# State-space scan: the differences of running sums move from ScalarE to GpSimd, four heads to an operation

### What is the reference?

```
dt = softplus(dt + dt_bias);  a = -exp(a_log)
xbar, la = xs * dt, dt * a                     # per token and head
a_cs = cumsum(la)                              # running sum within a chunk
decay[l, s] = exp(a_cs[l] - a_cs[s])  for s <= l, else 0      # per head, 128 x 128
y_diag = ((C B^T) * decay) @ xbar              # within the chunk
y_off  = C @ (state carried from the chunk before) * exp(a_cs)
y = y_diag + y_off + d_skip * xs
y = rmsnorm_per_group(y * silu(z)) * norm_g ;  x = x + y @ w_out
```

### What does the change do?

GpSimd gets a new function `gaps(n)`: one 128 x 512 subtraction that forms the differences of the running sums of all four heads into `m_buf`, with the heads' own sums (`cum_col`) broadcast along the columns. ScalarE's `step_exp` then waits for that (`sd_diff`), clips all 512 columns in one Relu in place, and takes the Exp as before. The waits that ScalarE had (rows, `sd_y`) move to GpSimd.

```diff
+        sd_diff = sem("sd_diff")
...
+            def gaps(n):
+
+                g, t = n // 2, n % 2
+                heads = "p (h n) -> p h n"
+                at = SSM_HEADS * t + PER_GROUP * g
+                pool.wait_ge(row_full[t], 16 * (g + 1))
+                if n == 0:
+                    pool.wait_ge(cum_neg, 2)
+                    pool.wait_ge(sx_silu, 16)
+                if n >= 2:
+                    pool.wait_ge(sd_y, n - 1)
+                pool.tensor_tensor(m_buf[t].rearrange(heads, h=PER_GROUP),
+                                   cum_col[:, at:at + PER_GROUP].unsqueeze(2).broadcast_to([P, PER_GROUP, P]),
+                                   row_buf[t].rearrange(heads, h=PER_GROUP), ALU.subtract).then_inc(sd_diff, 1)
...
                     for n in range(4):
+                        gaps(n)
                         skipped(n)
...
                         for n in range(2 * g + 4, min(2 * g + 6, 2 * GROUPS)):
+                            gaps(n)
                             skipped(n)
...
                 def step_exp(n):
                     g, t = n // 2, n % 2
-                    act.wait_ge(row_full[t], 16 * (g + 1))
-                    if n == 0:
-                        act.wait_ge(sx_silu, 16)
-                    if n >= 2:
-                        act.wait_ge(sd_y, n - 1)
-                    for r in range(PER_GROUP):
-                        h = PER_GROUP * g + r
-                        rs = slice(r * P, (r + 1) * P)
-                        i = act.activation(m_buf[t][:, rs], row_buf[t][:, rs], ACT.Relu, scale=-1.0,
-                                           bias=cum_col[:, SSM_HEADS * t + h:SSM_HEADS * t + h + 1])
-                    i.then_inc(sd_gap, 1)
+                    act.wait_ge(sd_diff, n + 1)
+                    act.activation(m_buf[t], m_buf[t], ACT.Relu).then_inc(sd_gap, 1)
                     act.wait_ge(sd_gap, n + 1)
                     act.activation(m_buf[t], m_buf[t], ACT.Exp, scale=-1.0).then_inc(sd_exp, 1)
```

### What did one profiled run look like?

One profiled execution on the slowest core, in us unless ns is written; L12 is line 12 of the kernel. 1 busy time (PEld: TensorE's weight loads), 2 busy tenths in 40 slices (PEclk: granted clock), 3 DMA queues, 4 the chain that ended last, 5 costly groups with the idle time before them and its releaser, 6 DMA issues.

```text
span 2071.5 us, 27708 instructions
## 1 busy us (share of the span) xinstructions
PE 2036.9 (98%) x10169; PEld 1710.3 (83%) x10169; DVE 1409.5 (68%) x1541; ACT 1199.5 (58%) x1386; POOL 95.5 (5%) x140
## 2 busy tenths in 40 slices
PE   9999999999999999998999999999999999999999
PEld 9988887778888888886888877888888899788887
DVE  6655457688898998988554675554544579785554
ACT  4454458677777877776444565444444465875442
POOL 1010002000000000010100110000000000220000
PEclk9999999999999999999999999999999999999999
DMA  8555444389999999998555444555555455445551
GB/s 306 185 188 186 176 139 146 127 302 367 362 382 372 364 378 353 377 387 322 203 183 185 180 143 158 188 182 184 182 185 192 151 166 194 163 153 186 192 190 41
DMA packets 68272, 467.19 MB, mean 226 GB/s; under 512 B 7776, under 2 KB 8176, under 8 KB 13520
## 3 DMA queue, kind: packets, MB, share of 16 engines
q1 hardware_dynamic: 63616, 455.24, 59.2%
q10 hardware_dynamic: 3536, 8.10, 1.3%
q0 software_dynamic: 1024, 2.56, 0.5%
HBM read 461.11 MB, written 4.75 MB: 225 GB/s over the span
## 4 chain that ended last, share of the span: by engine, by line
PE 86%; DVE 5%; ACT 4%; issue 2%; DMA 2%; DVEq 1%; ACTq 0%; POOL 0%; SPq 0%; POOLq 0%
PE gu L2161 15%; PE gu L2163 15%; PE gu L2162 15%; PE acc L2161 9%; PE acc L2163 9%; PE acc L2162 9%; DVE wlo L1314 2%; PE acc L2257 2%; PE acc L2259 2%; PE acc L2258 2%; ACT whi L714 1%; PE tp L2271 1%; PE tp L2190 1%; PE acc L2707 1%; DMA big<-y_rows,back_row 1%
## 5 line engine op out<-in xcount | busy, mean ns | idle before, releaser
L1314 DVE TENSOR_TENSOR wlo<-raw,whi 128x2048 fp32r<-128x2048 f32 (+2 forms) x435 | 986.4, 2271 | 358.1 <-ACT whi L714 357.2
L714 ACT ACTIVATE whi<-raw 128x2048 fp32r<-128x2048 f32 (+1 forms) x436 | 827.3, 1899 | 214.5 <-PE acc L2163 165.0
L2161 PE MATMUL gu<-whi,actA_hi 128*128 128x512 f32 (+1 forms) x1448 | 575.4, 397 | 2.0 <-DVE actA_lo L1335 1.5
L2163 PE MATMUL gu<-whi,actA_lo 128*128 128x512 f32 (+1 forms) x1448 | 564.2, 390 | 0.0
L2162 PE MATMUL gu<-wlo,actA_hi 128*128 128x512 f32 (+1 forms) x1448 | 563.2, 389 | 0.0
L2163 PEld LDWEIGHTS gu<-whi,actA_lo 128*128 128x128 f32 x1448 | 271.9, 188 | 57.7
L2161 PEld LDWEIGHTS gu<-whi,actA_hi 128*128 128x128 f32 x1448 | 272.3, 188 | 57.2 <-issue 5.0
L2162 PEld LDWEIGHTS gu<-wlo,actA_hi 128*128 128x128 f32 x1448 | 272.6, 188 | 52.1
L2161 PE MATMUL acc<-whi,hT_hi 128*128 128x512 f32 x656 | 256.2, 391 | 3.4 <-DVE wlo L1314 3.4
L2163 PE MATMUL acc<-whi,hT_lo 128*128 128x512 f32 x656 | 255.6, 390 | 0.0
L2162 PE MATMUL acc<-wlo,hT_hi 128*128 128x512 f32 x656 | 255.3, 389 | 0.0
(11 more groups left out here) (446 smaller groups left out, 2252.9 us busy)
## 6 DMA issues: line engine op xcount, KB each, us to landing
raw<-in_slabs SPq DMA_DIRECT2D x427, 1024.0 KB, 4.9
y_rows<-big ACTq DMA_DIRECT2D x7, 512.0 KB, 6.0
raw<-in_slabs SPq DMA_DIRECT2D x4, 576.0 KB, 3.7
hT_hi<-cum_rows ACTq DMA_DIRECT2D x8, 256.0 KB, 3.4
hT_lo<-cum_rows ACTq DMA_DIRECT2D x8, 256.0 KB, 4.7
raw<-in_slabs SPq DMA_DIRECT2D x2, 768.0 KB, 4.1
raw<-in_slabs SPq DMA_DIRECT2D x2, 640.0 KB, 3.8
x<-in_x SPq DMA_DIRECT2D x2, 512.0 KB, 4.3
```

The source lines that it names most:

```text
L714: act.activation(whi[:, n0 % SPLIT, 0:w], raw[:, n0 % RAW, 0:w], ACT.Copy).then_inc(slab_hi, 1)
L1314: dve.tensor_tensor(wlo[:, n0 % SPLIT, 0:w], raw[:, n0 % RAW, 0:w], whi[:, n0 % SPLIT, 0:w].bitcast(F32), ALU.subtract).then_inc(slab_spli ...
L2161: pe.matmul(o, xh, wh, start=start, stop=False)
L2163: return pe.matmul(o, xl, wh, start=False, stop=stop)
```

### What were the times without the change?

| what | value |
|---|---|
| runs | 2072.07 us median (2071.81 to 2073.89) |
| profiled execution | 2073.28 us, its span 2071.5 us |
| TensorE busy | 2036.9 us, 98% of the span |
| VectorE, ScalarE, GpSimd busy | 1409.5, 1199.5, 95.5 us |
| granted TensorE clock | 0.999 of full speed |
| the scan's stretch, 1770 to 1860 us | TensorE busy 84.67, VectorE 74.74, ScalarE 75.80, GpSimd 23.62 of 90 us |

### What was predicted before the run?

In the scan TensorE, VectorE and ScalarE, 83% to 94% busy, wait for each other in turn. Six groups at 1.1 us plus 0.5 for the first steps make +7.1 us: median 2079 us, range 2071 to 2085.

### What happened to the run time?

Change in run time: +0.4%.

The changed kernel takes 2080.11 us, the median of 6 runs (2078.97 to 2082.48), against 2071.68 for the kernel before on the same chip (6 runs, 2070.62 to 2073.89). The ratio is 1.004 with an interval of 1.003 to 1.005. The forecast was 2079.0 us in a range of 2071 to 2085. The profiled execution took 2079.87 us.

The account below looks back on a forecast made before the run.

Parts of the forecast that it names:

- the sum of +7.1 us: Whole program: six groups of the scan at 1.1 us each plus 0.5 us for the first four steps.
- ScalarE relieved: Scan: one Relu replaces four, saving 0.64 us a step, 10.2 in all; the clock feels at most 5.3 us.
- ScalarE's account: Two scan steps: ScalarE's work plus wait, 11.2 us; group lengthens 0.2 to 1.9 us, middle 1.1 taken.
- The subtraction: GpSimd's 128 x 512 subtraction in each scan step: 1.17 us, between bounds of 0.92 and 1.24.
- The wait: Even steps 4 to 14: ScalarE stands about 3.2 us each behind GpSimd's mean, power and subtraction.
- the 12 to 20: Sign: ScalarE's idle time before the new Relu sums to 12 to 20 us, mostly at even steps from 4.
- although ScalarE waits: Sign of being wrong: the group of two scan steps stays at 11.0 us although ScalarE waits.
- The lock: Scan: each subtraction can shut VectorE out about 1.03 us, 16.5 in all; not added to ScalarE's figure.
- above 2.3 us: Sign: VectorE's slab subtractions in the scan should show lengths above 2.3 us.
- TensorE's second product: Scan: TensorE's second product, with VectorE's mask product and slab subtractions, waits for what stands behind ScalarE's waiting Relu.
- GpSimd hides: Rival, even steps: subtraction ready before ScalarE's Relu, 0.64 us a step gained; -3 us, 2069 us, chance 0.10.
- The lock rules: Rival: GpSimd's subtractions caught behind slab subtractions more often, or take longer; +14 or more, about 2086 us, chance 0.11.

Follow-up runs that it names:

- the order: Changed kernel, whole, with GpSimd's subtraction of each even step from 4 on put ahead of the older group's mean and power: 2075.15 us, ratio 1.0015.
- the run for the wait: Changed kernel with the subtraction cut to 4 columns into a spare tile; the Relu reads the rows but still waits for GpSimd: 2071.09 us, ratio 0.9996.
- the run for the lock: Kernel before with one 512-column Relu on the rows, plus sixteen 128 x 512 GpSimd subtractions into a spare buffer nobody waits for: 2076.03 us, ratio 1.0023.
- the runs without GpSimd's reading: Kernel before with one 512-column Relu on the rows, GpSimd given nothing new (2066.73 us) or two memsets a step (2067.75 us).
- the three kernels that use it: Changed kernel in better order, GpSimd subtracting and clipping 128-column heads: all four 2082.73 us, two 2070.82, one 2069.12; ScalarE clips the rest.
- the later five: The changed kernel run once more, unchanged, in one set with two kernels sharing heads between GpSimd and ScalarE: 2080.8 us, ratio 1.0042.

### Why was the prediction right, and which terms were not?

The time was right to 1.1 us, the side and the place too. The terms behind it were not: the sum of +7.1 us was put down whole to ScalarE's waiting, which by the runs comes to about nothing once its saving is counted, and it left out the lock, which brings 9.3. That the total came out so near is luck.

- **ScalarE relieved.** The Relu takes 0.628 us (0.63 foreseen). The sentence "at most the 5.3 us" bounds it rightly; in the sum it is only a part of ScalarE's account (2 x 0.64 us a group). It is worth 4.9 us, nearly all of the bound.
- **The subtraction.** 1.03 us undisturbed, where 1.17 was taken between 0.92 and 1.24. The slope from the smaller products was the better guide. The longer ones, up to 2.02 us, were caught behind VectorE.
- **The wait.** 14.4 us in front of the Relu, within the 12 to 20. Seven waits make it up: 0.72, 0.80, 3.94, 2.73, 2.38 and 0.97 us at steps 2, 3, 4, 8, 10 and 12, and 2.86 at step 13. Steps 6 and 14 had none. So the six even steps stood 10.0 / 6 = 1.7 us each, not 3.2. The term of 7.1 us has the saving in it already, so it stands against saving and wait together: -4.9 + 4.4 = -0.5 us with the wait alone, 0.0 with the 4.9 of the order. In the run for the wait the sign that the prediction names for being wrong came true: the time stays as it was "although ScalarE waits". The middle between the account's two ends, 1.1 us a group, is what failed; its lower end, 0.2, was nearer. (A slip in the rows behind it is harmless: mean and power of group 3 took 1.38 us before, not 1.03, and the average is 2.2 us instead of 2.1.) The wait at an odd step came another way: its subtraction stood 3.96 us for TensorE's products two steps back, which were late themselves.
- **The lock, the step that failed.** "This bears the same figure out from the other side, and I don't add it to the first; the same delays would be counted twice." The runs show that they add: 9.3 us for the lock without a wait, 4.4 for the wait without a lock. Its upper size, 16.5 us, was nearly twice too large for an account, since 9.1 us of it showed up on VectorE in the run for the lock and some 6 in the changed kernel; in the run for the lock, what did show up reached the time in full. A wait term about 7 us too large and a lock of 9.3 us at nothing nearly cancelled: the total was right for wrong reasons.
- **Where the lock bites.** Slab subtractions "above 2.3 us" were announced. They have 2.309 us on average, as before (2.304); it is the mask product that grew, from 692 to 904 ns (two rows of the changed kernel, then two of before). When a slab subtraction and GpSimd met, it was mostly GpSimd that waited.

```profile
L1323 DVE TENSOR_TENSOR wlo<-raw,whi 128x2048 fp32r<-128x2048 f32 x11 | 25.4, 2309 | 3.5 <-ACT whi L732 3.5
L1962 DVE TENSOR_TENSOR aux<-aux 128x512 f32<-128x512 f32 x16 | 14.5, 904 | 7.7 <-ACT aux L1162 6.5
```

```profile
L1314 DVE TENSOR_TENSOR wlo<-raw,whi 128x2048 fp32r<-128x2048 f32 x14 | 32.3, 2304 | 5.2 <-ACT whi L714 5.2
L1953 DVE TENSOR_TENSOR aux<-aux 128x512 f32<-128x512 f32 x16 | 11.1, 692 | 4.2 <-ACT aux L1153 3.1
```

- **The way to TensorE.** "TensorE's second product" was named as waiting. It does at step 10 (2.30 us), but at steps 4 and 6 the transposes of an older group stand first (2.19 and 1.40 us), because their scaling is queued behind the late mask product; at step 6 1.04 us of this was there before.
- **The rivals.** "GpSimd hides" is out: the kernel became slower. Its size was sound, as the runs without GpSimd's reading gain 3.6 to 4.9 us. "The lock rules" had the right resource and the wrong victim: it had GpSimd caught behind slab subtractions, and it was VectorE's short operations that were caught. As a cause by itself the wait is out, too: with the better order 3.6 us of loss remain. So is the lock by itself, as the order gives back 4.9.

What stays open: the split of the 8.4 us in the changed kernel itself, where wait and lock delay the same instructions, is known only through kernels that have one of them; and the part of the clock, below.

### What carries over to other kernels?

An operation moved to GpSimd is paid for three times: in its own longer duration, in what stands ahead of it in GpSimd's list, and in VectorE's short SBUF operations that it locks out; price each with its own row, and add them, as the parts added up here to 0.4 us, unless a run shows that they overlap. Look for a lock's victims among the short instructions on the path (a mask product of 0.69 us that becomes 1.3), not among the long ones. If the work must move, put it ahead of anything in the list that waits for the engine it serves, and move only as much as is finished by the time it is asked for.

### What did the runs show of the hardware?

- VectorE comes free 0.14 us before the end of GpSimd's instruction that the trace reports, in the changed kernel (0.13 to 0.15 at its five lengthened mask products) as in the kernel before (0.14). The Trainium skill (SBUF — State Buffer, Who interferes with whom) says that the loser is blocked until the instruction ends; the measured time is slightly less.
- GpSimd's operation with a scalar of each partition takes 0.74 us for 128 columns, where a product of that size took 0.46 and a whole subtraction of 512 takes 1.03. The mask product was not lengthened beside it (697, 697 and 694 ns in the three kernels that use it), though GpSimd was busy 80.6 of 90 us in the first of them and the two overlapped at 13 of its 16 steps. Why is not settled.
- A memset of GpSimd, which only writes, left VectorE's mask product at 696 ns but lengthened its scaling, of one SBUF tensor by a scalar of each partition, from 378 to 454 ns in the mean.
- TensorE's clock fell inside the scan in the profiled execution of the changed kernel, which it did not do in that of the kernel before (1.00). Windows of 2 us around the second fall, columns as in the earlier trace rows:

```profile
1832.00:1834.00 2.00, 0.00 (x0) 0.03 (x1) 1.91 (x4) 1.36 (x3) 0.00 (x0) 0.92 0.35 89
1834.00:1836.00 2.00, 2.00 (x9) 2.00 (x10) 1.83 (x6) 0.51 (x2) 0.35 (x2) 0.50 1.04 226
...
1838.00:1840.00 2.00, 2.00 (x8) 1.71 (x7) 1.91 (x6) 1.68 (x3) 0.87 (x2) 0.50 0.02 9
```

After standing 2.30 us TensorE worked at a granted clock of 0.50, the level of 1.2 GHz, for about 6.8 us, and after the 2.19 us at step 4 for about 3.4 (the products at 1798.27 take 1.61 us and not 1.00). Half of these 10.2 us, 5.1, is work that TensorE did not do in them; the 3.5 us by which it is busy longer are about that, less the 1.7 that the kernel before lost in the same way at 414 us. Among the six runs of the changed kernel the two with a mean clock of 0.999 have a span of 2077.2 us, the one with 0.996 has 2080.7. So a stall can cost more than its length. The median span is 1.1 us above 2077.2 in these six runs and 1.9 in the later five, so an estimate of the clock's part in the median is one to two microseconds. No experiment isolated it.
